# A gate product ahead of the first scores, an earlier first normalisation, and later checks on TensorE

**Profile.** The page is one execution under the profiler, slowest core; times in us unless marked ns, Lnnn a source line. Parts: engine busy times, 40 slices in busy tenths (PEclk is TensorE's granted clock), DMA queues, the critical chain, the costliest instruction groups (busy, mean ns, idle before and its releaser), DMA issues. The chain is left out here.

```text
span 1739.9 us, 25630 instructions
## 1 busy us (share of the span) xinstructions
PE 1585.1 (91%) x8728; PEld 992.4 (57%) x8728; DVE 538.9 (31%) x1335; ACT 406.8 (23%) x879; POOL 218.6 (13%) x178
## 2 busy tenths in 40 slices
PE   5999989999999988888889999899999899878886
PEld 2665656555675555455456656566558555545454
DVE  3056754311134111111241557542111531111113
ACT  4133235510131111111132232453001311111110
POOL 0003200000001232232100032000000023222220
PEclk8999999999999999999989999999999999999998
DMA  9612335442337999999983024416132399999993
GB/s 363 253 54 98 85 121 189 155 153 98 144 121 289 338 384 383 357 379 395 359 285 114 25 97 101 154 49 206 64 130 97 121 369 363 387 368 355 385 357 122
DMA packets 164605, 385.77 MB, mean 222 GB/s; under 512 B 20988, under 2 KB 58876, under 8 KB 163968
## 3 DMA queue, kind: packets, MB, share of 16 engines
q1 hardware_dynamic: 140976, 340.28, 52.8%
q0 software_dynamic: 16992, 24.96, 5.9%
q10 hardware_dynamic: 6512, 18.90, 2.9%
HBM read 375.42 MB, written 31.98 MB: 234 GB/s over the span
## 5 line engine op out<-in xcount | busy, mean ns | idle before, releaser
L785 PE MATMUL ab<-hT,slot 128*128 128x384 f32 x1344 | 450.8, 491 | 8.4 <-PEq L813 4.7
L785 PEld LDWEIGHTS ab<-hT,slot 128*128 128x128 f32 x1344 | 255.0, 192 | 191.1 <-issue 22.1
L785 PE MATMUL vb<-slot,arena 128*64 128x256 f32 x2560 | 302.5, 390 | 64.0 <-PEq L836 64.0
L785 PEld LDWEIGHTS vb<-slot,arena 128*64 128x64 f32 x2560 | 202.1, 140 | 147.4 <-issue 85.8
L689 POOL DMA_INDIRECT expert_sums<-arena,sum_index x72 | 112.9, 1568 | 356.2 <-POOLq L678 167.9
L2152 DVE SCALAR_TENSOR_TENSOR arena<-vb,unit_gate,arena 128x128 f32<-128x128 f32 x80 | 28.1, 351 | 378.2 <-DVEq L2151 378.2
L785 PE MATMUL ab<-slot,hT 128*128 128x384 f32 (+1 forms) x384 | 118.1, 463 | 0.0
L785 PE MATMUL vb<-nat,arena 128*64 128x512 f32 (+2 forms) x464 | 109.9, 534 | 1.7 <-PEq L962 1.2
L819 PEld LDWEIGHTS ab<-con,arena 128*128 128x128 f32 x532 | 59.4, 143 | 77.4 <-issue 76.0
L785 PE MATMUL vb<-yT,slot 128*128 128x384 f32 x288 | 103.0, 486 | 0.0
L1445 ACT ACTIVATE con<-ab,sm 128x384 f32<-128x384 f32 x64 | 37.3, 582 | 275.7 <-ACTq L1339 275.6
(11 more groups left out here) (274 smaller groups left out, 1487.2 us busy)
## 6 DMA issues: line engine op xcount, KB each, us to landing
slot<-in_w_up SPq DMA_DIRECT2D x64, 2048.0 KB
slot<-in_w_mod SPq DMA_DIRECT2D x24, 2048.0 KB
slot<-in_w_mgate SPq DMA_DIRECT2D x32, 1024.0 KB
nat<-in_w_down SPq DMA_DIRECT2D x32, 1024.0 KB, 17.5
slot<-in_w_in SPq DMA_DIRECT2D x10, 2048.0 KB
arena<-in_w_down SPq DMA_DIRECT2D x16, 1024.0 KB, 19.5
hT<-in_w_down SPq DMA_DIRECT2D x16, 1024.0 KB, 20.4
slot<-in_w_out SPq DMA_DIRECT2D x4, 2048.0 KB
```

The costliest lines, as they stand in the source:

```text
L785: i = nc.tensor.matmul(out, lhsT, rhs, start=start, stop=stop, skip_group_check=True)
```

**Starting point.**

| | before |
|---|---|
| time, median of 3 | 1746.79 us |
| the profiled execution's own time | 1741.86 us |
| its span | 1739.9 us |
| TensorE products busy | 1585.1 us (91%) |
| VectorE busy | 538.9 us (31%) |
| ScalarE busy | 406.8 us (23%) |
| GpSimd busy | 218.6 us (13%) |
| mean granted clock of TensorE | 0.972 |
| read and written in HBM | 234 GB/s over the span |

**Reference program.**

```python
h = rms_norm(x, lw['norm1_g']) * (1 + sc1) + sh1
(aq, af_f, af_b, ai, ag, bq, bk, bv, cu, dq, dk, dv) = _split(h @ lw['w_in'], IN_SIZES)
...
y_a, s_fin = hgrn_mixer(aq, af_f, af_b, ai, ag, lb, lw['hg_onorm'], s0)
...
y_c = pool_mixer(cu, lw['pool_w'], lw['pool_scale'])
y_b = window_attn(axial_rope(q_b), axial_rope(k_b), v_b, ctx[0], ctx[1], lw['win_sink'])
y_d = natten(q_d, k_d, v_d, ctx[2], ctx[3], lw['na_rpb'])
g_a, g_b, g_c, g_d = jnp.split(jax.nn.sigmoid(h @ lw['w_mgate'] + lw['b_mgate']), N_BRANCH, axis=-1)
merged = (g_a * (y_a @ wb[offs[0]:offs[1]]) + g_b * (y_b @ wb[offs[1]:offs[2]])
          + g_c * (y_c @ wb[offs[2]:offs[3]]) + g_d * (y_d @ wb[offs[3]:offs[4]]))
x = x + g1 * (merged @ lw['w_out'])
h2 = rms_norm(x, lw['norm2_g']) * (1 + sc2) + sh2
x = x + g2 * moe(h2, ...)
```

**Modification.** A gate product (that of unit 6) with its sigmoid goes ahead of the first scores, and the fill then runs the branch product alone. VectorE normalises the first pair ahead of the first fill. TensorE's check that the values are evacuated moves from the head of the loop over the two directions of the recurrence to just before the first products that read them. The signal that the attention is read out comes from ScalarE in place of a drain of TensorE. VectorE signals once after unit 11 of the second pass that the first six chunks of `merged` are there, and TensorE waits for the last two only at the seventh term of the first output chunk.

```diff
--- before.py
+++ after.py
@@ -488,7 +488,8 @@
         ya_ready = sem("y_from_scalar_ready")
         gb_ready = sem("gb_ready")
         gb_free = sem("gb_free")
-        merged_ready = sem("merged_ready")
+        merged_ready = sem("last_merged_chunks_ready")
+        merged_begun = sem("first_merged_chunks_ready")
         sc_ready = sem("sc_ready")
         hid_full = [sem("hid_full0"), sem("hid_full1")]
         si_ready = sem("si_ready")
@@ -953,7 +954,6 @@
                 for i in range(EARLY):
                     project(i)
 
-                pe.wait_ge(vproj_done, 1).then_inc(vproj_done, -1)
                 for r in range(2):
 
                     def pair_of_banks():
@@ -992,6 +992,8 @@
                                           QE[64 * h2:64 * h2 + 64, pr, P * t:P * t + P], True, True, True)
                                 if pr == 1:
                                     last.then_inc(vfull[banks[h2]], 1)
+                    if r == 0:
+                        pe.wait_ge(vproj_done, 1).then_inc(vproj_done, -1)
                     for t in range(NT):
                         pe.wait_ge(att_ready, 1).then_inc(att_ready, -1)
                         banks = pair_of_banks()
@@ -1068,6 +1070,7 @@
                 for t in range(NT):
                     group(a, lambda o: trans(o, [qkr[:, t, P * j:P * j + P] for j in range(4)]))
                     group(a, lambda o: trans(o, [nat[:, t, 896 + P * j:896 + P * j + P] for j in range(4)]))
+                gate_of(PASSES[0], EARLY_UNITS)
                 pe.wait_ge(qkt_ready, 1).then_inc(qkt_ready, -1)
 
                 def scores(j):
@@ -1093,7 +1096,9 @@
                 def fill(step, open_mod):
 
                     for kind, x in step:
-                        if kind == "unit":
+                        if kind == "unit" and x == EARLY_UNITS:
+                            branch_of(PASSES[0], x)
+                        elif kind == "unit":
                             gated(PASSES[0], x)
                         if open_mod:
                             mod_turned()
@@ -1128,7 +1133,6 @@
                         return last
                     group(a, pv)
 
-                pe.drain().then_inc(attention_done, 1)
                 gate_of(PASSES[1], 0)
                 pe.wait_ge(ya_ready, 1).then_inc(ya_ready, -1)
                 branch_of(PASSES[1], 0)
@@ -1136,11 +1140,18 @@
                     gated(PASSES[1], u)
                 flush()
 
-                pe.wait_ge(merged_ready, 1).then_inc(merged_ready, -1)
+                pe.wait_ge(merged_begun, 1).then_inc(merged_begun, -1)
                 wo = [slot(), slot()]
+
+                def out_chunk(o, c):
+                    for k in range(KC):
+                        if c == 0 and k == KC - 2:
+                            pe.wait_ge(merged_ready, 1).then_inc(merged_ready, -1)
+                        last = mm(o[:, 0:T], wview(wo[k // 4][1], 4)[:, k % 4, c:D:KC], merged[:, k, :],
+                                  k == 0, k == KC - 1, k == KC - 1)
+                    return last
                 for c in range(KC):
-                    group(v, lambda o: run(o[:, 0:T], [(wview(wo[k // 4][1], 4)[:, k % 4, c:D:KC], merged[:, k, :])
-                                                       for k in range(KC)]))
+                    group(v, lambda o: out_chunk(o, c))
                 release.extend([freed[wo[0][0]], freed[wo[1][0]]])
                 mean_square()
                 for _ in range(2):
@@ -1502,6 +1513,7 @@
                         empty(lambda o: f(qkT[:, 4 * k:4 * k + 4, P * t:P * t + P],
                                           o[:, :].rearrange("p (a b) -> p a b", b=P), ACT.Copy))
                 tell(qkt_ready)
+                gates(PASSES[0], EARLY_UNITS)
 
                 def exps(j):
                     for m, i in enumerate(PAIRS[j]):
@@ -1514,9 +1526,9 @@
 
                 def fill(step):
                     for kind, x in step:
-                        if kind == "unit":
+                        if kind == "unit" and x > EARLY_UNITS:
                             gates(PASSES[0], x)
-                        else:
+                        elif kind == "mod":
                             mod_row()
 
                 steps = attention_fill(l)
@@ -1541,6 +1553,7 @@
                         return last
                     empty(out_of)
                 tell(ya_ready)
+                act.sem_inc(attention_done, 1)
                 for u in range(UNITS):
                     gates(PASSES[1], u)
                 warm(ACT.Sqrt)
@@ -1985,8 +1998,8 @@
 
                 steps = attention_fill(l)
                 scaled(0)
+                normalised(0)
                 open_mod = fill(steps[0], None)
-                normalised(0)
                 for j in range(len(PAIRS)):
                     if j + 1 < len(PAIRS):
                         scaled(j + 1)
@@ -1996,6 +2009,8 @@
                     dve.wait_ge(s_free, 1).then_inc(s_free, -1)
                 for u in range(UNITS):
                     gated(1, u)
+                    if u == UNITS - 5:
+                        dve.sem_inc(merged_begun, 1)
                 tell(merged_ready)
                 scales(1)
 
```

**Effect.** Faster: a run takes 0.63% less time than it did.

| | before | after |
|---|---|---|
| time, median | 1742.58 us (1737.66 to 1750.47, 13 runs) | 1732.71 us (1727.42 to 1737.74, 13 runs) |
| ratio to before | | 0.9937, 95% interval 0.9917 to 0.9957 |
| the profiled execution's own time, its span | 1741.86 us, 1739.9 us | 1732.71 us, 1730.7 us |
| TensorE products busy | 1585.1 us | 1587.2 us |
| VectorE, ScalarE busy | 538.9, 406.8 us | 539.5, 407.1 us |

By the ratio the change saves 11.0 us of 1742.6 (7.5 to 14.5). The busy times differ by 2.1 us at most; what went is idle time of TensorE.

What follows compares the result with a forecast made beforehand. TensorE was taken to bound the kernel where the change acts. The terms 3.6 + 0.6 + 1.5 + 0.5 = 6.2 us a layer, 12.4 us in two, led from 1746.8 to about 1734.5 us; predicted 1735 us, range 1728 to 1744 us.

Steps and rivals of the forecast that it cites:

- 3.6 us at the scores: First and second scores of the attention: 5.3 us covered less 1.7 us of waiting kept, saving 3.6 us a layer.
- 0.6 us at the end of the attention: End of the attention: the drain and its 0.99 us stop go, taken as 0.6 us a layer.
- 1.5 us ahead of the output projection: Ahead of the output projection: of a 2.1 us stop a layer, 1.5 us saved; the flush of the slots stays.
- 0.5 us ahead of the second half of the projections: Ahead of the projections' second half: of a 1.07 us stop, 0.5 us kept as saving, since VectorE's scan paces what follows.
- Moving a gate product of about 5.3 us ahead of the first scores covers the 1.67 us: First layer, before the first scores: a gate product of about 5.3 us moved there covers TensorE's 1.67 us stop.
- I had kept 1.7 us for these stops: Second scores: 1.7 us of waiting a layer for the fill's two units, taken off the 5.3 us.
- banks of the fill that come free late: Strongest counter-case: second scores wait for the fill's banks longer than the 5.3 us saved, say 8 us a layer; about 1752 us.
- the drain and its 0.99 us stop go: End of the attention: the drain and its 0.99 us stop disappear; 0.6 us taken.
- only the stops can be won: Where the change acts: TensorE stops only where a VectorE or ScalarE result is late; only those stops can be won.

**Why the total came as predicted and two of its steps did not.**

The prediction was 1735 us, a saving of 12.4 us, by four terms per layer: 3.6 us at the scores, 0.6 us at the end of the attention, 1.5 us ahead of the output projection and 0.5 us ahead of the second half of the projections. The kernel took 1732.7 us; by the ratio to the kernel before, 0.9937 (0.9917 to 0.9957), it saved 11.0 us. That the size held is in part luck: the first two were too large and met the last, which was too small, and a part of the gain came from TensorE's clock, which the prediction put at nothing. The interval of the saving, 7.5 to 14.5 us, is also wide against the terms, 1.0 to 7.2 us for two layers.

**The main cause.** Most of the gain comes from normalising the first pair of heads on VectorE ahead of the fill, the merging units that stand between the first and the second scores. That edit alone saved 7.8 us (ratio 0.9955, 0.9932 to 0.9979), as much as it saved together with the gate product moved ahead of the first scores (0.9950). Before, VectorE normalised the pair from 253.14 to 256.24 us, after both units of the fill, while TensorE already waited for it to free the banks of the second scores. Moved ahead, these 3.1 us fall into a time in which VectorE waits anyway, and the stop of 3.00 us in the second scores is gone. The best measure of this is the time from one fixed product, the transposes that follow a stop of 0.62 us ahead of the first scores, to VectorE's first read of the second scores and to TensorE's next gate product after them. Between the two stand 14 transposes, which show the clock:

| us from those transposes | VectorE reads second scores, first layer | next gate product, first and second layer | stops of TensorE between, first layer | the 14 transposes, first and second layer |
|---|---|---|---|---|
| before | 26.5 | 31.3, 31.2 | 5.4 | 2.6, 2.6 |
| gate product ahead alone | 25.8 | 30.8, 31.0 | 5.6 | 3.0, 3.3 |
| normalising ahead alone | 21.8 | 25.1, 25.1 | 2.4 | 1.8, 1.8 |
| these two, without the other edits | 22.7 | 28.4, 27.6 | 2.9 | 2.9, 3.2 |
| whole change | 22.7 | 28.8, 28.8 | 2.9 | 3.3, 3.2 |
| whole change without the gate product ahead | 23.1 | 26.4, 26.2 | 2.4 | 1.8, 1.8 |

**The step that failed at the scores: "Moving a gate product of about 5.3 us ahead of the first scores covers the 1.67 us", counted as a saving.** It covered them, and they came back. With the gate product ahead alone, and the pair normalised after the fill as before, the ratio was 1.0015 (0.9991 to 1.0038). The product is work that TensorE otherwise does between the first and the second scores, just while VectorE and ScalarE work the first pair. Taken away from there, TensorE reaches the second scores about 3 us before VectorE turns to them (249.4 against 252.4 us with the whole change), and the stops of 0.24, 0.51 and 2.11 us appear. The prediction had TensorE reach the second scores about when VectorE turns to the two units of the fill, and so it was (249.4 and 249.2 us); but the units and a modulation row kept VectorE until 252.4 us. I had kept 1.7 us for these stops; they measured 2.86 us. So the term was 3.6 us a layer and measured 2.5 us in the first layer and 2.4 us in the second. The mechanism I named, banks of the fill that come free late, was right; that the same mechanism makes the gate product's move worthless I did not see. Whether the move does harm is not settled by the times. The whole change without it took 1725.9 us, ratio 0.9904 (0.9877 to 0.9931), against 1732.7 us with it, though the intervals overlap; without the other edits the two times are the same, 1734.5 us without the move and 1734.4 us with it. The profiles point to harm: the next gate product came 25.1 to 26.4 us after the transposes in the kernels that normalise early and leave the gate product in the fill, and 27.5 to 28.8 us in those that move it, in both layers. Half a microsecond of that are stops, most of the rest is the half clock behind the second scores.

**The step that failed after the attention: "the drain and its 0.99 us stop go".** The drain went and the stop stayed, at 1.06 us. It was not the drain. With the whole change and half the bytes in the load of the next gate weights the stop was gone in both layers. The load is asked for when a slot comes free; in the first layer TensorE ends its work 8.2 us after that request, with and without the drain, and the weights let it go on after 8.9 to 9.8 us. So the stop is as long as the load is late: 0.70 us with the normalising ahead alone, 1.67 us with the whole change but the gate product. The term of 0.6 us was 0. That earlier savings made TensorE come sooner and wait longer does not show: the request moves with it. Why the load took 8.9 us in one kernel and 9.8 us in another stays open.

**The output projection: 1.5 us a layer predicted, 1.37 and 1.34 us measured.** The stop fell from 2.08 to 0.71 and 0.74 us. The rest may be the flush of the slots, which the prediction left in place; no run took it out, so this is not shown.

**The later check that the values are evacuated: 0.5 us a layer predicted, 1.07 us measured.** The stop of 1.07 us ahead of the second half of the projections was there in both layers and is in neither now. I held back half because VectorE's scan would pace what follows. It does not take it back: the three stops at the products of the recurrence's first direction were 0.50, 0.57 and 0.29 us and are 0.51, 0.57 and 0.29 us. In the first layer TensorE stood 1.01 us late going into this stretch, from the slower start, and 0.23 us early coming out of it, and was still 0.28 us early at the transposes ahead of the first scores. In the second layer the first of the three stops grew from 0.26 to 0.40 us, so a little was taken back there.

**The sum.** By stops the two layers give 4.9 + 2.7 + 2.1 + 0 = 9.7 us, predicted 7.2 + 3.0 + 1.0 + 1.2 = 12.4 us. The spans of the two profiled executions differ by 9.2 us, and the medians by 9.9 us. The base was 4 us off as well: 1746.79 us was the median of three runs, and of 13 it was 1742.58 us. A forecast in microseconds inherits such an error; the predicted ratio, 0.9932, does not.

**What the prediction left out: the clock.** It said that only the stops can be won. In the kernel before, TensorE ran at half clock behind the stop of 1.67 us and again behind that of 3.00 us. The same 16 products of a gate took 5.96 us behind the first scores there, and 5.40 us where the whole change has them. With the normalising ahead alone the granted clock around the scores was 1.00 in both layers, and the next gate product came 6.2 and 6.1 us sooner than before: in the first layer 3.0 us of that are stops, and the products between took some 3.1 us less. With the gate product moved too, the half clock is behind the second scores in both layers, and the gain is 2.9 and 3.6 us, with the whole change 2.5 and 2.4 us. So there 5 us of stops and some 1.5 us of clock stand against the 8.7 us (5.2 to 12.2) that the two edits at the scores saved; what is left of the difference is within the interval.

In the routing the profile with the normalising alone ran at 0.77 against 0.94 and lost about 7 us against the kernel before, on work that no edit touched. Each kernel was profiled once, but the mean granted clock was taken of every execution, and it is not fixed for a kernel: over the 13 executions of the changed kernel it ran from 0.965 (1737.74 us, the slowest) to 0.975 (1728.40 us), over 31 of the kernel before from 0.965 to 0.974. So stretches of half clock differ between executions of one kernel, and the clock is worth as much as a term of the sum. Whether the half clock behind the second scores returns in every execution of the changed kernel stays open.

**What to carry to other kernels.**

Between two engines that hand work back and forth, time the whole loop (here from the first scores to VectorE's first read of the second) and not the stop: work that fills a stop is worth nothing if it is taken from a place inside the loop where it was hiding something. Move the small work of the slower engine into its own waiting time first. Before a stop is put down to the instruction ahead of it, look at what else the next instruction needs, weights on their way above all. Halve their bytes and see whether the stop goes: here it did, from 1.06 us to none.

**What the runs showed of the hardware.**

TensorE was granted either the full 2.4 GHz or half of it, 1.2 GHz, and around the scores the half-clock stretches lay behind short stops. In the kernel before, the products around the stops of 1.67 and 3.00 us ran slow: in the first layer four score products against the cached keys took 0.67 us behind the stop of 3.00 us, and 0.42 us just ahead of it. With the whole change this happened once in a layer, behind the stops of 0.51 and 2.11 us; with the normalising ahead alone, whose stops were 1.67 and 0.69 us, in neither layer. With the whole change but the gate product, with nearly the same two stops (1.66 and 0.69 us), the products behind the first of them ran slow in both layers, and the clock was 0.95 over 35 us of the first. So stops of the same length did and did not bring the slow clock. The Trainium skill, page "TensorE: Matmul & The Clock Gate", section "Part 1: The HAM clock gate", says that throttled is the default state and that activity releases it, and calls the number of slow products at a kernel's start variable from run to run of one kernel. The traces here are in the middle of kernels and one for each, and agree as far as nearly equal stops were followed by different clocks.

The longest stop at the scores was 3.00 us, and I had not expected a half-clock stretch behind stops this short.

With the full weights of 2 MB the gate product after the attention started 8.9 to 9.8 us after their request in the first layer, and 8.7 to 9.6 us in the second, in kernels whose code for this load is the same.
